# Projection lanes of a two-layer hybrid trunk: one generator per token tile, or two to three per tile

## The chip, the cores and the metric

The kernel runs as one program on the 8 cores of one Trainium2 chip. Every core works on its own share and none talks to another. The time is that of the slowest core, in microseconds on the device; lower is better.

## The reference

Two transformer layers with a gated ConvFFN, for two groups of tokens: context ("prompt") tokens and latent ("sample") tokens. The change touches only how the q, k and v projections are ordered, so the reference is cut to these.

```python
def even_mixer(h, w_in, g_qn, g_kn, g_cq, w_uq, g_ckv, w_ukv, w_out, rope, ctx):
    q_a, k_a, v_a, cq, ckv, kpe = jnp.split(h @ w_in, SPLIT_E, axis=-1)
    q_a = rmsnorm(q_a.reshape(B, T, N_HEADS_A, HEAD_DIM), g_qn)
    k_a = rmsnorm(k_a.reshape(B, T, N_KV_A, HEAD_DIM), g_kn)
    q_b = (rmsnorm(cq, g_cq) @ w_uq).reshape(B, T, N_HEADS_B, QK_NOPE + QK_ROPE)
    ckv = rmsnorm(ckv, g_ckv)
    if rope is not None:          # latent tokens only
        q_a, k_a = apply_rope(q_a, cos_a, sin_a), apply_rope(k_a, cos_a, sin_a)
        q_b_pe, kpe = ...
    ...                           # attention A (GQA), attention B (latent), w_out

def odd_mixer(h, w_in, sink, w_out, rope, ctx):
    q, k, v = jnp.split(h @ w_in, SPLIT_O, axis=-1)
    if rope is not None:
        q, k = apply_rope(q, cos_c, sin_c), apply_rope(k, cos_c, sin_c)
    ...                           # windowed GQA C, w_out

# every layer: modulation(cond, w_mod, b_mod) = silu(cond) @ w_mod + b_mod, 6 vectors
# x = x + g1 * mixer(norm(x)); x = x + g2 * conv_ffn(norm(x))
```

## The kernel before

Each core holds 512 context tokens (two sequences of 256) and 772 latent tokens (its 512 with a halo of 130 on either side), feature-major in SBUF. Tokens are projected in tiles of 128: 4 context tiles, 7 latent tiles of which the last has 4 tokens; in the odd layer 514 latent q tokens, 5 tiles of which the last has 2 tokens.

**Streams.** There is no scheduler. Instructions stand on each engine in the order in which Python emits them, and each engine works through its own in that order. A helper waits for every tracked read and write before it issues (`op` at L175, `mm_group` at L190, `dma` at L213, `mm_burst` at L154), so nearly all rows have one of these four lines.

**Lanes.** `run_lanes` (L529) takes a list of generators and a width. It keeps up to `width` of them active and goes round: one step (one `yield`) of each active lane, then the next round. A lane that ends is given the next generator of the list at the start of the next round. Each lane owns its scratch (`tmA`, `tmB`, `tmbf`, `ssb`, `scr`, `oring`) and two PSUM banks. A step is mostly one instruction. When all lanes run the same generator from the same round on, they stay aligned: each round issues the same instruction once per lane.

**The four stages that the change touches**, in the order of the program:
- `chain_p0` (L1214), 4 context tiles, width 3: per tile `even_q_side` (q of A with head norm, then cq with row norm), `even_qb` (q of B from cq) and `even_kv_side` (k, v, ckv, kpe, and four output DMAs on SP's queue). A tile has 65 steps and one that ends it, so three tiles take 66 rounds and the fourth, alone, 66 more: 132.
- `chain_sq` (L1241), 7 latent tiles, width 4: `even_q_side` and `even_qb`, both with a rotary step, `rope_tm` (L717), which is six tensor_tensor on POOL (GpSimd). 100 rounds, four tiles and then three. Rope of q A works on 128x256 halves, rope of q B on 128x128. Behind the lanes, POOL's queue has 16 loads of `winekv`, each of which waits for the one before.
- `chain_p1` (L1429), 4 context tiles, width 4, odd layer: `odd_q` in two halves of 512 columns, then `odd_kv`. 26 rounds.
- `chain_q1` (L1476), 5 latent q tiles behind 7 `chain_k1` and 4 `chain_c1` in one list of width 4: `odd_q` with rope, one half after the other. 92 rounds.

**The modulation stream.** The modulation vectors come from `w_mod` in 24 blocks of 512 columns (1 MB each in bf16, read as f32). Four are done before anything else. The other 20 are a background generator, `mod_gen` (L603): per block 1 step that issues the load on POOL's queue, 4 steps of 8 matmuls 128x2, 1 add, 3 empty steps, so 9 steps (10 for two of the blocks). It has two buffers, `wmring`, so the load of a block waits for the matmuls of the block before the last one. Each round of the stage of `chain_p0` runs one step of it (`background=True`, `pump()` at L642), and each burst of the even layer's context attention one more (32 bursts). `ensure_mod(20)` (L1232) then runs what is left to the end, behind `out_proj` and ahead of `chain_sq`. Counted from the program: 14 blocks and 4 steps of a 15th stand in the stage of `chain_p0`, 18 blocks are done when attention ends, 2 are left for `ensure_mod(20)`.

**Around it.** After context attention POOL issues the 8 loads of `woute` (`load_w`, L706), one at a time since all write one tracked buffer, then `out_proj` (64 matmuls 128x512) runs, then the rest of the stream, then the stage of `chain_sq`.

## Time and profile before

| | before |
|---|---|
| median of 2 runs | 2258.34 us (2256.75 to 2259.93) |
| the profiled execution | 2259.18 us |
| its slowest core, core 6, first to last instruction | 2258.1 us |
| spans of the eight cores | 2234.8 to 2258.1 us |
| mean granted TensorE clock | 0.790 to 0.796 |
| chain that ended last, by engine | PE 42%, DMA 16%, issue 14%, ACT 12%, DVE 11%, POOL 3% |
| even layer: context lanes, context attention | 129 to 262 us, 262 to 327 us |
| loads of `woute`, `out_proj` | 324 to 359 us, 359 to 377 us |
| latent q-side lanes (`chain_sq`), loads of `winekv` | 377 to 503 us, 499 to 552 us |
| odd layer: context lanes (`chain_p1`) | 1527 to 1553 us |
| odd layer: latent lanes (`chain_k1`, `chain_c1`, `chain_q1`) | 1632 to 1727 us |

A row of the timeline gives the start, the length, the engine, the source line of the helper, the operation, output and inputs, and in brackets how long the engine was idle before it and what ended that wait. Rows of equal kind that follow each other are merged: "x24" is 24 instructions, and the length goes from the first start to the last end.

### The profile page before, as it was taken

What the parts mean: (1) busy time and instruction counts of PE and PEld (TensorE: products, weight loads), DVE (VectorE), ACT (ScalarE), POOL (GpSimd) and SP (SyncE); (2) the same over time, 40 slices, a digit from 0 to 9 for tenths busy, and PEclk for the clock granted to TensorE, in tenths of its full rate; (3) what the DMA queues carried; (4) which work ended last, traced back from release to release, by engine and by line L of the source; (5) the groups of instructions that cost most, each with busy time, mean ns of one, the idle gap of its engine ahead of it and who ended that gap; (6) DMA issues with size and microseconds to landing.
All of it is one profiled execution on the core that took longest, in us unless ns stands there. A gap on an engine that the chain in (4) does not pass through costs nothing.

```text
span 2258.1 us, 32211 instructions; the slowest of 8 cores (2234.8 to 2258.1 us)
## 1 busy us (share of the span) xinstructions
PE 1399.3 (62%) x8965; PEld 818.7 (36%) x8997; DVE 835.1 (37%) x1698; ACT 969.5 (43%) x2348; POOL 235.9 (10%) x535
## 2 busy tenths in 40 slices
PE   3125454332233787798949997946444666899793
PEld 2013322211222333343426664523222444666462
DVE  1312133122332233655456663121322444666313
ACT  3212450332352787366554442026724883444204
POOL 0011100431312000000000000000063000000000
PEclk7556557665666899789979998977576988999897
DMA  7479913012111000000223332330001001233231
GB/s 157 60 103 143 148 19 58 1 54 55 38 38 25 6 1 1 1 1 1 38 45 57 57 57 39 54 52 16 18 16 24 15 3 27 49 66 58 48 65 75
DMA packets 55957, 100.99 MB, mean 45 GB/s; under 512 B 4836, under 2 KB 37476, under 8 KB 55784
## 3 DMA queue, kind: packets, MB, share of 16 engines
q0 software_dynamic: 42816, 75.31, 21.5%
q1 hardware_dynamic: 12968, 23.62, 3.2%
q8 instruction: 79, 1.29, 0.2%
q14 instruction: 94, 0.77, 0.1%
HBM read 168.39 MB, written 5.83 MB: 77 GB/s over the span
## 4 chain that ended last, share of the span: by engine, by line
PE 42%; DMA 16%; issue 14%; ACT 12%; DVE 11%; POOL 3%; ACTq 1%; DVEq 0%; SPq 0%; POOLq 0%
PE bank L190 28%; ACT arena L175 12%; PE bank L154 11%; DVE arena L175 11%; DMA arena<-w_mod 5%; DMA arena<-w_in_e 4%; POOL arena L175 3%; DMA arena<-w_out_e 3%; PE bank L175 3%; DMA arena<-w_in_o 1%; DMA arena<-xs 1%; DMA arena<-w_down_r 1%; ACTq L110 1%; DVEq L110 0%; DMA arena<-cb_ckv 0%
## 5 line engine op out<-in xcount | busy, mean ns | idle before, releaser
L190 PE MATMUL bank<-arena 128*128 128x256 bf16 (+10 forms) x6186 | 903.6, 299 | 426.2 <-DMA arena<-w_in_e 91.1
L190 PEld LDWEIGHTS bank<-arena 128*128 128x128 bf16 (+1 forms) x6218 | 556.2, 102 | 765.4 <-issue 564.6
L175 ACT ACTIVATE arena<-bank 128x386 bf16<-128x386 f32 (+4 forms) x1150 | 426.3, 498 | 298.7 <-PE bank L190 179.5
L175 ACT ACTIVATE arena<-arena 128x1 f32<-128x1 f32 (+15 forms) x556 | 283.5, 525 | 546.7 <-DVE arena L175 385.0
L154 PE MATMUL bank<-arena 128*128 128x386 bf16 (+4 forms) x2112 | 405.5, 331 | 121.0 <-ACT arena L175 67.0
L175 DVE SCALAR_TENSOR_TENSOR arena<-bank,arena 128x255 f32<-128x255 f32 (+5 forms) x479 | 257.4, 538 | 294.7 <-PE bank L190 240.6
L154 PEld LDWEIGHTS bank<-arena 128*128 128x128 bf16 (+2 forms) x2112 | 191.2, 106 | 331.5 <-issue 275.9
L175 PE MATMUL bank<-arena 128*128 128x128 bf16 (+3 forms) x667 | 103.6, 297 | 304.2 <-DVE arena L175 145.4
L175 PEld LDWEIGHTS bank<-arena 128*128 128x128 bf16 (+3 forms) x667 | 74.7, 145 | 334.8 <-issue 327.5
L175 ACT ACTIVATE arena<-bank,arena 128x256 f32<-128x256 f32 (+6 forms) x318 | 162.9, 539 | 56.4 <-PE bank L190 40.5
L175 DVE TENSOR_TENSOR arena<-arena 110x257 bf16<-110x257 bf16 (+7 forms) x291 | 130.4, 475 | 137.7 <-ACT arena L175 134.6
L175 POOL TENSOR_TENSOR arena<-arena 128x64 f32<-128x64 f32 (+5 forms) x378 | 147.4, 425 | 242.9 <-ACT arena L175 186.9
L175 ACT COPY arena<-bank 128x256 bf16<-128x256 bf16 (+16 forms) x183 | 70.8, 411 | 223.9 <-PE bank L175 169.5
L175 DVE TENSOR_TENSOR arena<-bank,arena 64x256 bf16<-64x256 f32 (+5 forms) x183 | 74.4, 410 | 189.7 <-PE bank L190 79.4
L175 DVE RECIPROCAL arena<-bank 64x386 f32<-64x386 f32 x32 | 82.4, 2574 | 154.3 <-PE bank L154 148.1
L175 DVE COPY arena<-bank 128x256 bf16<-128x256 bf16 (+9 forms) x108 | 40.0, 389 | 243.4 <-PE bank L175 203.6
L175 DVE TENSOR_TENSOR arena<-arena,bank 128x256 bf16<-128x256 f32 (+2 forms) x176 | 80.2, 456 | 127.8 <-ACT arena L175 106.9
L213 POOL DMA_DIRECT2D arena<-w_up_r x44 | 23.3, 529 | 553.1 <-PE bank L190 451.0
L175 DVE CAST arena<-bank 128x128 bf16<-128x128 f32 (+1 forms) x132 | 55.5, 421 | 34.8 <-PE bank L190 21.4
L175 ACT CAST arena<-arena 128x128 bf16<-128x128 f32 (+5 forms) x60 | 25.9, 476 | 95.0 <-POOL arena L175 74.7
L213 POOL DMA_DIRECT2D arena<-w_out_e x16 | 8.5, 531 | 458.5 <-PE bank L154 357.1
L175 DVE TENSOR_REDUCE arena<-arena 128x2 f32<-128x128 f32 (+2 forms) x31 | 13.0, 427 | 108.2 <-ACT arena L175 108.2
(24 smaller groups left out, 198.9 us busy)
## 6 DMA issues: line engine op xcount, KB each, us to landing
arena<-w_mod POOLq DMA_DIRECT2D x24, 1024.0 KB, 11.8
arena<-w_up_r POOLq DMA_DIRECT2D x44, 512.0 KB, 5.2
arena<-w_down_r POOLq DMA_DIRECT2D x16, 704.0 KB, 6.2
arena<-xf SPq DMA_DIRECT2D x16, 512.0 KB, 5.3
arena<-w_out_e POOLq DMA_DIRECT2D x16, 256.0 KB, 3.7
arena<-xs SPq DMA_DIRECT2D x6, 512.0 KB, 5.3
arena<-w_in_e POOLq DMA_DIRECT2D x8, 360.0 KB, 4.5
arena<-w_in_o POOLq DMA_DIRECT2D x8, 320.0 KB, 4.2
```

Of the source, the lines that this page charges most:

```text
L110: eng.h.wait_ge(sem, val)
L154: ins = self.nc.tensor.matmul(out, l, r, start=st_, stop=sp_)
L175: ins = fn(*args, **kw)
L190: ins = self.nc.tensor.matmul(out, l, r, start=(i == 0), stop=(i == n - 1))
L213: ins = q.h.dma_start(out=out, in_=in_)
```

## The change

The chains are cut into generators of their own, and the lists of generators are written so that different kinds stand next to each other. Nothing is computed in another way, and the number of instructions is the same. `chain_p0` becomes three per tile, `chain_sq` two, `chain_p1` three, `chain_q1` two.

```diff
-        def even_q_side(hT_ap, h_t, t0, n, QaT, cqnT, tok_off, ropeA=None):
+        def even_qa(hT_ap, h_t, t0, n, QaT, tok_off, ropeA=None):
             bk, bt = proj_tm(hT_ap, h_t, t0, n, wine, 0, 512)
...
+
+        def even_cq(hT_ap, h_t, t0, n, cqnT, tok_off):
             bk, bt = proj_tm(hT_ap, h_t, t0, n, wine, 768, 1152)
...
-        def chain_p0(ti, t0, n, QaT=QaT, cqnT=cqnT, QbT=QbT, KaT2=KaT2, Va=Va, ckvnT=ckvnT, kpeT2=kpeT2):
-            yield from even_q_side(hTp.ap, hTp.t(), t0, n, QaT, cqnT, t0)
+        def chain_p0a(ti, t0, n, QaT=QaT):
+            yield from even_qa(hTp.ap, hTp.t(), t0, n, QaT, t0)
+
+        def chain_p0b(ti, t0, n, cqnT=cqnT, QbT=QbT):
+            yield from even_cq(hTp.ap, hTp.t(), t0, n, cqnT, t0)
             yield from even_qb(cqnT, t0, n, QbT)
+
+        def chain_p0c(ti, t0, n, KaT2=KaT2, Va=Va, ckvnT=ckvnT, kpeT2=kpeT2):
             yield from even_kv_side(("proj", hTp.ap, hTp.t(), t0, wine, 512, 1152), n, KaT2, Va, ckvnT, kpeT2, t0, ti, outs=t0)
-        run_lanes([chain_p0(ti, t0, n) for ti, (t0, n) in enumerate(ttiles(TP))], background=True)
+        gl_ = []
+        for ti, (t0, n) in enumerate(ttiles(TP)):
+            gl_ += [chain_p0b(ti, t0, n), chain_p0a(ti, t0, n), chain_p0c(ti, t0, n)]
+        run_lanes(gl_, background=True)
...
-            run_lanes([chain_sq(ti, t0, n) for ti, (t0, n) in enumerate(ttiles(TS))], width=4)
+            gl_ = []
+            for ti, (t0, n) in enumerate(ttiles(TS)):
+                gl_ += [chain_sqb(ti, t0, n), chain_sqa(ti, t0, n)]
+            run_lanes(gl_, width=4)
...
-        run_lanes([chain_p1(ti, t0, n) for ti, (t0, n) in enumerate(ttiles(TP))], width=4)
+        gl_ = []
+        for ti, (t0, n) in enumerate(ttiles(TP)):
+            gl_ += [chain_p1q(ti, t0, n, 0), chain_p1q(ti, t0, n, 1), chain_p1k(ti, t0, n)]
+        run_lanes(gl_, width=4)
...
             run_lanes(width=4, gens=[chain_k1(jt) for jt in range(NK1T)] + [chain_c1(ti) for ti in range(4)] +
-                      [chain_q1(ti, q0, n) for ti, (q0, n) in enumerate(ttiles(TQ1))])
+                      [chain_q1(ti, q0, n, hf) for ti, (q0, n) in enumerate(ttiles(TQ1)) for hf in (0, 1)])
```

Counted from the two programs, the rounds of the four stages go from 132 to 106, from 100 to 102, from 26 to 29 and from 92 to 78. The step counts of one generator with its ending step: q A 20 (14 in the context stage, without rope), cq with q B 31 (24 in the context stage), k/v side 30.

On PE, between the last context attention of the even layer (the row 128x256) and the first latent projections. `128x512 x64` is `out_proj`, `128x2` are blocks of `w_mod`, 32 matmuls each. Before:

```order
L190 MATMUL bank<-arena 64x512 x2
L154 MATMUL bank<-arena 128x256 x18
L190 MATMUL bank<-arena 128x512 x64
L190 MATMUL bank<-arena 128x2 x64
L190 MATMUL bank<-arena 128x512 x32
L175 MATMUL bank<-arena 128x128 x16
```

and with the change:

```order
L190 MATMUL bank<-arena 64x512 x2
L154 MATMUL bank<-arena 128x256 x18
L190 MATMUL bank<-arena 128x512 x64
L190 MATMUL bank<-arena 128x2 x160
L190 MATMUL bank<-arena 128x384 x8
L190 MATMUL bank<-arena 128x512 x8
```

Behind `out_proj` stand 5 blocks in place of 2, and the first projections alternate between cq (128x384) and q A (128x512).

On POOL, the loads of `w_mod` around those of `w_out_e`, and the ropes of the latent lanes behind them (128x256 belongs to q A, 128x128 and 128x8x16 to q B):

```order
-L213 DMA arena<-w_mod 128x8x512 x18
+L213 DMA arena<-w_mod 128x8x512 x16
 L213 DMA arena<-w_out_e 128x1024 x8
-L213 DMA arena<-w_mod 128x8x512 x2
-L175 TENSOR_TENSOR arena<-arena 128x256 x24
-L175 TENSOR_TENSOR arena<-arena 128x128 x16
-L175 TENSOR_TENSOR arena<-arena 128x8x16 x8
+L213 DMA arena<-w_mod 128x8x512 x4
+L175 TENSOR_TENSOR arena<-arena 128x256 x12
+L175 TENSOR_TENSOR arena<-arena 128x128 x8
+L175 TENSOR_TENSOR arena<-arena 128x8x16 x4
+L175 TENSOR_TENSOR arena<-arena 128x256 x6
```

Two loads of `w_mod` move behind those of `w_out_e`, and the ropes come in groups of 12 and 6 in place of 24.

On ACT, the beginning of the latent lanes. Before:

```order
L175 ACTIVATE arena<-bank 128x512 x4
L175 ACTIVATE arena<-arena 128x8 x8
L175 CAST arena<-arena 128x512 x4
L175 COPY arena<-bank 64x4x128 x4
L175 ACTIVATE arena<-bank 128x384 x4
```

and with the change:

```order
L175 ACTIVATE arena<-arena 128x8 x2
L175 COPY arena<-bank 128x3x128
L175 COPY arena<-bank 128x384 x3
L175 CAST arena<-arena 128x512
L175 COPY arena<-bank 128x384
L175 CAST arena<-arena 128x512
L175 COPY arena<-bank 64x4x128 x2
L175 CAST arena<-arena 128x768 x2
```

The cast 128x512, which waits for a rope of q A, stood behind and ahead of the same work of the other lanes; now copies of the cq/q B lanes stand between and behind the two casts.

## Rows read from the trace of the kernel before

**Rows 1.** Busy time of each engine, share of the span, instructions: the page.
```profile
PE 1399.3 (62%) x8965; PEld 818.7 (36%) x8997; DVE 835.1 (37%) x1698; ACT 969.5 (43%) x2348; POOL 235.9 (10%) x535
```

**Rows 2.** Windows: busy time by engine, granted clock, DMA share, GB/s.
```profile
core 6: us, PE busy (x) PEld busy (x) DVE busy (x) ACT busy (x) POOL busy (x), PEclk, DMA share, GB/s
141.00:262.00 121.00, 52.01 (x687) 35.58 (x688) 22.24 (x80) 27.08 (x87) 14.38 (x17) 0.60 1.02 146
...
324.00:359.00 35.00, 1.17 (x4) 0.34 (x6) 1.25 (x3) 2.90 (x8) 5.75 (x10) 0.50 0.45 65
...
395.00:450.00 55.00, 20.85 (x117) 13.01 (x119) 10.41 (x25) 17.84 (x42) 27.89 (x48) 0.63 0.00 1
450.00:503.00 53.00, 22.95 (x110) 10.83 (x108) 10.50 (x23) 16.48 (x43) 21.99 (x38) 0.72 0.17 56
```

**Rows 3.** Groups by form, PE, 141 to 262 us: count | busy us, mean ns | idle before.
```profile
L190 PE MATMUL bank<-arena 128*128 128x2 bf16 x480 | 17.3, 166 | 58.9 <-DMA arena<-w_mod 56.5 <-DVE arena L175 2.5
```

**Rows 4.** Timeline of PE, even-layer context lanes: start, us, what, [idle before].
```profile
154.28 0.99 PE L190 MATMUL bank<-arena 128*128 128x2 bf16 x32 [18.16 <-DMA arena<-w_mod]
...
238.61 4.64 PE L190 MATMUL bank<-arena 128*128 128x2 bf16 x48 [3.92 <-DMA arena<-w_mod]
...
260.86 0.35 PE L190 MATMUL bank<-arena 128*128 128x2 bf16 x8 [4.25 <-DMA arena<-w_mod]
```

**Rows 5.** Timeline of POOL, attention to out_proj.
```profile
323.71 0.55 POOL L213 DMA_DIRECT2D arena<-w_out_e  x1 [47.67 <-ACT arena L175]
...
355.40 1.78 POOL L213 DMA_DIRECT2D arena<-w_mod  x2 [0.34 <-issue]
```

**Rows 6.** Timeline, the first four w_mod blocks with nothing beside them.
```profile
35.16 1.93 POOL L213 DMA_DIRECT2D arena<-w_mod  x2 [32.76 <-PE bank L175]
...
47.73 0.99 PE L190 MATMUL bank<-arena 128*128 128x2 bf16 x32 [13.32 <-DMA arena<-w_mod]
...
54.81 0.99 PE L190 MATMUL bank<-arena 128*128 128x2 bf16 x32 [6.09 <-DMA arena<-w_mod]
...
60.53 0.99 PE L190 MATMUL bank<-arena 128*128 128x2 bf16 x32 [4.73 <-DMA arena<-w_mod]
```

**Rows 7.** Timeline of PE, out_proj and the blocks behind it.
```profile
359.34 17.07 PE L190 MATMUL bank<-arena 128*128 128x512 bf16 x94 [33.07 <-DMA arena<-w_out_e]
376.83 1.39 PE L190 MATMUL bank<-arena 128*128 128x2 bf16 x33 [0.42 <-DVE arena L175]
```

**Rows 8.** Timeline of DVE at the start of the latent q-side lanes.
```profile
386.12 5.21 DVE L175 MEMSET arena<- 32x6176 bf16 x1 [1.34 <-ACT arena L175]
...
396.13 3.57 DVE L175 TENSOR_TENSOR arena<-arena 128x512 f32<-128x512 f32 x4
```

**Rows 9.** Timeline of POOL through the latent q-side lanes.
```profile
397.02 17.76 POOL L175 TENSOR_TENSOR arena<-arena 128x256 f32<-128x256 f32 x24 [39.85 <-DVE arena L175]
434.03 10.18 POOL L175 TENSOR_TENSOR arena<-arena 128x128 f32<-128x128 f32 x24 [19.25 <-ACT arena L175]
459.01 13.23 POOL L175 TENSOR_TENSOR arena<-arena 128x256 f32<-128x256 f32 x18 [14.80 <-DVE arena L175]
488.92 7.74 POOL L175 TENSOR_TENSOR arena<-arena 128x128 f32<-128x128 f32 x18 [16.67 <-ACT arena L175]
499.00 0.62 POOL L213 DMA_DIRECT2D arena<-w_in_e  x1 [2.35 <-PE bank L175]
```

**Rows 10.** Timeline of POOL, the last odd-layer q tile.
```profile
1710.26 4.53 POOL L175 TENSOR_TENSOR arena<-arena 2x256 f32<-2x256 f32 x6 [5.61 <-ACT arena L175]
1720.24 4.52 POOL L175 TENSOR_TENSOR arena<-arena 2x256 f32<-2x256 f32 x6 [5.45 <-ACT arena L175]
```

**Rows 11.** Timeline of PE, odd layer: context lanes' start and end, last q tile.
```profile
1527.43 9.21 PE L190 MATMUL bank<-arena 128*128 128x512 bf16 x32 [31.52 <-DMA arena<-w_in_o]
...
1552.74 0.87 PE L154 MATMUL bank<-arena 128*128 128x256 bf16 x6 [0.50 <-DVE arena L175]
...
1726.71 1.50 PE L154 MATMUL bank<-arena 128*110 128x257 bf16 x6 [0.74 <-DVE arena L175]
```

20 lines of the change are left out of this document (12 added, 8 removed).

## The prediction

> **What bounds the kernel now.** I read the page's totals first: no engine is full, PE is busy for 62% of the span and POOL for 10% [rows 1]. So the question is what each of the four changed stages waits for, and a table of windows says it. In the stage of `chain_p0` (141 to 262 us) PE works 52 of 121 us, while the DMA share is 1.02 [rows 2]. The groups by form show whom PE waits for: the small matmuls 128x2 of the modulation stream stand there 480 times, which is 15 blocks of 32, and before them PE was idle for 58.9 us, 56.5 of them for `w_mod` [rows 3]. This stage runs at the pace of the `w_mod` loads: the first block's matmuls start at 154.28, the 15th block's at 260.86 [rows 4], 106.6 us for 14 blocks or 7.6 us a block.
>
> The stage of `chain_sq` is another kind. No DMA runs, and PE (21 and 23 us), ACT (18 and 16) and POOL (28 and 22) are all about half idle in the two windows of 55 and 53 us [rows 2]. POOL's timeline shows why: the ropes come in four groups, 17.76 + 10.18 + 13.23 + 7.74 = 48.9 us, with gaps of 19.25, 14.80 and 16.67 us, together 50.7 [rows 9]. The four lanes are aligned: all rope, then all do something else while POOL waits. POOL's last rope ends at 488.92 + 7.74 = 496.7, and the first load for the next stage follows at 499.00 [rows 9].
>
> **The change part by part.** The sum is made against the profiled execution, 2259.2 us (span 2258.1 and 1.1 around it), 0.9 above the median of 2258.3.
>
> *Context lanes of the even layer.* 132 rounds become 106, and each round carries one step of the stream. 132 steps are 14 blocks and 4 steps; 106 steps are 11 blocks and 6 steps, that is the matmuls of 12 blocks in place of 15. While the loads set the pace, the stage ends with the matmuls of the 12th block, which before start at the latest at 238.61 (that row starts with them [rows 4]); 260.9 − 238.6 = 22.3, less a few steps behind them: **−21 us**. Are the loads still the pace? Without its waits for `w_mod` the stage before took 121 − 56.5 = 64.5 us for 132 rounds. The same work in 106 rounds is 0.6 us a round, so nine rounds cost 5.5 us, under the 7.6 of a load. Yes, with some room.
>
> *Attention, loads of `woute`, `out_proj`.* The 32 pumps of attention now cover blocks 12 to 15 and issue the load of the 16th. Nothing there waits for `w_mod` before. It all moves 21 us earlier as it is: 0.
>
> *What is left of the stream.* Behind `out_proj` stand 5 blocks in place of 2, as the rows of PE's order show. Before, POOL issued both loads at 355.40, right behind the last load of `w_out_e` [rows 5], `out_proj` (359.34 to 376.4) covered them, and PE went on at 376.83 after 0.42 us [rows 7]. Now the 16th block has landed long before, the 17th can be issued at that place, but the 18th needs the buffer of the 16th, whose matmuls stand on PE behind the whole of `out_proj`. So the 18th and 19th are issued only as it ends, and the 20th when the 18th is used. The same pattern stands at the start of the kernel: two loads issued at 35.16, used at 47.73 and 54.81, and the next at 60.53 [rows 6]. That is 25.4 us for three blocks, and 1 us for their matmuls: **+26 us**, with PE, DVE and POOL idle. Queued behind the wait on PE are the first projections of `chain_sq`, and on DVE the two memsets of 5.2 us that end at 391.3 before any of the lanes' DVE work [rows 8]; all of it is late by the same 26. PE's clock will have dropped in that idle time, as it stands at 0.50 (1.2 GHz) in the window of the `woute` loads [rows 2]; four slow projections still fit ahead of the end of the memsets, so I add nothing.
>
> So this half gains 21 and gives back 26: the total of 20 blocks is the same, and three of them move from a place where they were hidden behind lane work to one where nothing hides them.
>
> *Latent q-side lanes.* 100 rounds become 102, so rounds say nothing; what counts is what a round costs. I walk through POOL, on the clock of before, with 0.74 us a rope instruction of q A (17.76 / 24) and 0.42 for q B (10.18 / 24) [rows 9]. The first two q A lanes start rope at about 395.5 (two lanes of DVE work ahead of it and not four, before it was 397.0) and take 12 x 0.74 = 8.9, to 404.4. In that time the two q B lanes pass norm, transposes and both projections, which wait for nothing on POOL, and only their last copies stand behind the casts that wait for the ropes. Their 12 ropes follow at once, to 409.5. Then both q A lanes are at their end and a new one of each kind starts; a q A lane needs a projection, square, reduce, rstd and two multiplies before its rope. The gap of 14.80 held these for three lanes in step, with the end of the lanes ahead of them [rows 9]; for one lane I take half, 7 us: the first true gap. From there on one lane of each kind arrives at a time, at rounds 26, 33, 37, 44, 53, 57, 64, 68, 77 and 84, with 4.4 us of POOL work for a q A and 2.6 for a q B. Their gaps I put at 0 to 4.6 us each, some 15 together. So the ropes end near 395.5 + 48.9 + 7 + 15 = 466.4, and since the lane that sits on dynamic scratch has then ended too, the loads of `winekv` start with no further wait. 499.0 − 466.4: **−33 us**. Everything behind these 16 loads, issued one after the other, moves with them.
> Bounds: POOL without a gap would end at 444.4 (−54.6); gaps as wide as before, none (0). I take a value between them, nearer the full one, since a gap of 15 to 19 us with three or four lanes in step is for the most part the same instruction once for each lane.
>
> Here the Trainium skill has a rule against the change. The row first: the four DVE multiplies 128x512 with both inputs in SBUF took 3.57 us while ropes had begun [rows 8], 0.89 each. In "SBUF — State Buffer", section "Who interferes with whom", it says that a DVE instruction with two SBUF inputs and a GpSimd one that reads SBUF exclude each other, whoever comes second waiting in full. By that rule each of the 7 multiplies, now in the middle of somebody's ropes, would hold POOL for up to its own length; by the row alone POOL's 0.74 a rope already holds what overlap there was.
>
> *Odd layer.* `chain_p1` runs from 1527.4 to the first attention at 1552.7 [rows 11] with PE nearly always busy (its first 32 matmuls alone take 9.21); 26 rounds or 29 change little: 0, at most 2 either way. In `chain_q1` the last tile has 2 tokens and costs full length: two halves one after the other, with ropes from 1710.26 and 1720.24, 10 us apart [rows 10], and attention at 1726.71 [rows 11]. Now both halves run side by side, but their 12 ropes still take 9.1 us on POOL and both projections come first: **−3 us** (0 to −10).
>
> Sum: −21 + 26 − 33 + 0 − 3 = −31. **2259.2 − 31 = 2228 us.**
>
> **The rivals.**
> *Uneven lanes hold each other up.* Engines are in order, so a cast on ACT that waits for a rope also stops the copies of the three other lanes behind it; the ACT rows of the change show just that. If this costs the latent lanes most of what alignment cost, POOL's gaps stay near 45 us and the gain is 8: 26 − 21 − 8 − 3 = −6, 2253 us. For it: each round still has four steps, and there are two more rounds. Against it: ropes of two lanes are half as long as of four.
> *The same mechanism in full, slower than before.* If mixed rounds are so much dearer that nine of them cost more than the 7.6 us of a load, which is at 0.85 us a round, the context lanes gain nothing, and with gaps as before in the latent lanes the 26 us at `ensure_mod` stand alone: 2285 us. It decides from there on, and worse rounds would add to it.
> *POOL becomes full.* Lanes find their own spacing, POOL has no gap: 26 − 21 − 54.6 − 3 = −52.6, 2207 us. For it: POOL has half of the stage's time as work, more than any other engine. Against it: the lead of a lane is long, and only four run.
> *Ropes and DVE exclude each other.* 7 multiplies of 0.89 us [rows 8] in front of ropes are up to 6 us more on POOL: 2234 us. This is what the section named above would give.
>
> **How the numbers follow.** My forecast 0.57, the exclusion 0.09, lanes holding each other up 0.14, POOL full 0.15, slower than before 0.05. About 2% is what a measurement of this kernel can tell from no change: below 2213 or above 2304. Only the full POOL and the lower edge of my own case reach below 2213: faster 0.16. Even the slower rival stays within 2%, so slower 0.02 and the same 0.82. The range goes from the full POOL, 2206, to the held-up lanes, 2250.
>
> **What would show it.** In the trace of the changed kernel: context attention of the even layer starts near 241 in place of 262; the loads of `w_out_e` start near 303; behind `out_proj`, near 356, PE is idle for three waits of about 12, 6 and 5 us for `w_mod`; the latent lanes start near 383; POOL's ropes there take 49 us in all with gaps of some 22; the first load of `winekv` is issued near 471. I am wrong if the context lanes end later than 245 (the loads are not the pace), if the 18th block is issued before `out_proj` ends, or if the ropes spread over more than 85 us.

## The result, and the profile after

Eleven runs of the changed kernel have a median of 2252.3 us, ten of the kernel before beside them 2260.9 us. The ratio is **0.996, with a 95% interval of 0.9949 to 0.9972**: about 9 us faster where 31 were forecast (2228 us, in a range from 2206 to 2250). A few executions of any of these kernels are some per cent slower than the rest (one of the eleven, 2310.4 us); ratios, intervals and profiles here are of the others alone, medians in us are of all. Where two kernels were run in different series, their ratios to before compare them better than their medians. The profiled execution has a span of 2247.2 us; the medians of the eight cores' spans are 2242.4 after and 2250.5 before, 8.1 apart.

The page's totals have hardly moved (they answer [rows 1]):

```profile
PE 1422.4 (63%) x8997; PEld 823.7 (37%) x8997; DVE 833.4 (37%) x1698; ACT 972.7 (43%) x2348; POOL 235.0 (10%) x535
```

The windows of the stages (they answer [rows 2]; core 3, same columns) show that the work moved all the same. In the context lanes PE now works 52 of 98 us and the DMA share is still 1.03; further on is a stretch of 50 us, from the last loads of `w_out_e` over `out_proj` to the end of the modulation stream, in which PE works 19.

```profile
138.00:236.00 98.00, 51.87 (x562) 34.45 (x562) 22.09 (x74) 28.73 (x86) 11.69 (x14) 0.62 1.03 146
...
325.00:375.00 50.00, 19.37 (x192) 10.32 (x192) 6.98 (x14) 0.00 (x0) 4.05 (x5) 0.67 0.66 95
...
395.00:483.00 88.00, 48.19 (x213) 22.55 (x213) 19.16 (x42) 32.64 (x78) 47.76 (x84) 0.69 0.06 18
```

PE's timeline at the end of the context lanes, and then behind `out_proj` (it answers [rows 4, 7]): attention starts at 237.38, and in place of one pair of blocks after 0.42 us there are three waits for `w_mod`. The row of `out_proj` holds 96 matmuls, its own 64 and the 32 of the first block behind it.

```profile
235.95 0.78 PE L190 MATMUL bank<-arena 128*128 128x2 bf16 x24 [5.94 <-DMA arena<-w_mod]
...
237.38 1.01 PE L154 MATMUL bank<-arena 128*128 128x256 bf16 x4 [0.28 <-DVE arena L175]
...
334.07 16.45 PE L190 MATMUL bank<-arena 128*128 128x512 bf16 x96 [32.92 <-DMA arena<-w_out_e]
350.94 0.94 PE L190 MATMUL bank<-arena 128*128 128x2 bf16 x32 [0.42 <-DVE arena L175]
362.49 0.99 PE L190 MATMUL bank<-arena 128*128 128x2 bf16 x32 [10.61 <-DMA arena<-w_mod]
370.20 0.99 PE L190 MATMUL bank<-arena 128*128 128x2 bf16 x32 [6.72 <-DMA arena<-w_mod]
375.26 9.91 PE L190 MATMUL bank<-arena 128*128 128x2 bf16 x64 [4.07 <-DMA arena<-w_mod]
```

POOL's timeline from the `w_out_e` loads on (it answers [rows 5, 9]): the 18th and 19th block are issued only as `out_proj` ends, and the ropes stand in nine groups where there were four.

```profile
299.02 0.55 POOL L213 DMA_DIRECT2D arena<-w_out_e  x1 [27.50 <-DVE arena L175]
...
328.63 0.90 POOL L213 DMA_DIRECT2D arena<-w_mod  x1
351.07 0.88 POOL L213 DMA_DIRECT2D arena<-w_mod  x1 [21.55 <-PE bank L190]
...
364.04 0.87 POOL L213 DMA_DIRECT2D arena<-w_mod  x1 [10.38 <-PE bank L190]
395.04 13.76 POOL L175 TENSOR_TENSOR arena<-arena 128x256 f32<-128x256 f32 x24 [30.13 <-DVE arena L175]
420.67 6.84 POOL L175 TENSOR_TENSOR arena<-arena 128x256 f32<-128x256 f32 x11 [11.87 <-DVE arena L175]
430.05 4.98 POOL L175 TENSOR_TENSOR arena<-arena 128x256 f32<-128x256 f32 x7 [2.54 <-DVE arena L175]
437.76 2.91 POOL L175 TENSOR_TENSOR arena<-arena 128x128 f32<-128x128 f32 x6 [2.73 <-ACT arena L175]
444.25 2.31 POOL L175 TENSOR_TENSOR arena<-arena 128x128 f32<-128x128 f32 x5 [3.58 <-ACT arena L175]
451.57 4.98 POOL L175 TENSOR_TENSOR arena<-arena 128x256 f32<-128x256 f32 x7 [5.01 <-DVE arena L175]
457.78 2.31 POOL L175 TENSOR_TENSOR arena<-arena 128x128 f32<-128x128 f32 x5 [1.23 <-ACT arena L175]
462.56 4.97 POOL L175 TENSOR_TENSOR arena<-arena 128x256 f32<-128x256 f32 x7 [2.48 <-DVE arena L175]
475.73 7.38 POOL L175 TENSOR_TENSOR arena<-arena 4x256 f32<-4x256 f32 x12 [8.20 <-DVE arena L175]
483.18 0.62 POOL L213 DMA_DIRECT2D arena<-w_in_e  x1
```

One profiled core is a poor base for 20 us. In one execution of before the first `w_out_e` load starts 172.5 to 182.3 us after the first `w_mod` load, by core, and the profiled core 6 is the 182.3. So from here on a stage is the median over the eight cores of a run, each read from that core's timelines of POOL and PE: **P**, first `w_mod` load of the context stage to first `w_out_e` load; **M**, start of `out_proj` to the last matmuls of the stream; **L**, from there to the first `winekv` load, which is the latent q-side stage with its two memsets; then `chain_p1` (**p1**) and the stage of `chain_q1` (**q1**).

```
us, median of 8 cores         P      M      L     p1     q1
before                     176.2   17.5  122.2   25.0   96.3
after                      160.6   40.2  107.7   26.3   96.3
after - before             -15.6  +22.7  -14.5   +1.3      0
forecast                     -21    +26    -33      0     -3
```

These add up to −6.1; with 1.4 us more between the first and the last issue of the `winekv` loads (52.1 against 50.7) −4.7. The run times say −9 and the core medians of the spans −8; the few us between are within what stages of different cores differ by. Two limits of these numbers matter below. In before the last two blocks stand in one row, so M ends there with the first of the two and in after with the last: about 1 us of M's rise and of L's fall is only this. And a stage differs from execution to execution: the same split lanes have an L of 107.7 here and of 105.8 to 108.0 in four other kernels below (read to the copy of `winekv` where nothing is loaded), the same whole lanes 122.2 here and 123.3 in one other.

POOL's timelines divide L further: the time up to the first rope, the stretch from the first rope to the end of the last, and in that stretch the rows of POOL's work and the gaps between them. The other kernels are those of the experiments.

```
us, median of 8 cores      to first rope   first to last   POOL rows   gaps      L
before                              20.2            99.6        49.1   50.6  122.2
after                               19.8            87.8        50.4   37.4  107.7
before, half projections            20.2            93.8        48.9   44.8  116.3
after, half projections             19.8            78.9        50.4   28.4   98.8
before, half ropes                  20.2            77.6        25.6   52.0  100.1
after, half ropes                   19.8            79.2        25.9   53.3   99.1
after, both halves                  19.8            69.3        25.9   43.4   89.1
after, other order, 102 rounds      26.2            90.8        49.4   41.5  117.3
after, other order, 93 rounds       26.0            86.4        48.0   38.4  113.3
after, casts on VectorE             19.8            88.3        51.7   36.4  108.2
after, casts on GpSimd              19.8            92.3        60.4   31.9  112.0
```

### The profile page after: what moved, and what is told of

The parts are those of the page before. It is cut to its first block, busy times and chain, and to the rows that moved or that the text cites. A ratio compares the mean times of both kernels' runs of the same rounds, so it can differ in the third digit from the quotient of the medians.

```text
span 2247.2 us, 32177 instructions; the slowest of 8 cores (2233.2 to 2247.2 us)
## 1 busy us (share of the span) xinstructions
PE 1422.4 (63%) x8997; PEld 823.7 (37%) x8997; DVE 833.4 (37%) x1698; ACT 972.7 (43%) x2348; POOL 235.0 (10%) x535
## 3 DMA queue, kind: packets, MB, share of 16 engines
q0 software_dynamic: 42816, 75.31, 21.6%
## 4 chain that ended last, share of the span: by engine, by line
PE 43%; DMA 17%; issue 13%; ACT 12%; DVE 10%; POOL 3%; ACTq 0%; DVEq 0%; SPq 0%; POOLq 0%
PE bank L190 30%; ACT arena L175 12%; PE bank L154 11%; DVE arena L175 10%; DMA arena<-w_mod 5%; DMA arena<-w_in_e 3%; POOL arena L175 3%; DMA arena<-w_out_e 3%; PE bank L175 2%; DMA arena<-w_in_o 2%; DMA arena<-xs 1%; DMA arena<-w_down_r 1%; ACTq L110 0%; DMA arena<-ca_k 0%; DVEq L110 0%
## 5 line engine op out<-in xcount | busy, mean ns | idle before, releaser
L190 PE MATMUL bank<-arena 128*128 128x256 bf16 (+10 forms) x6218 | 934.1, 304 | 419.7 <-DMA arena<-w_in_e 93.2
L190 PEld LDWEIGHTS bank<-arena 128*128 128x128 bf16 (+1 forms) x6218 | 565.8, 104 | 774.0 <-issue 577.2
L175 ACT ACTIVATE arena<-arena 128x256 f32<-128x256 f32 (+14 forms) x556 | 283.8, 525 | 541.0 <-DVE arena L175 378.6
L175 POOL TENSOR_TENSOR arena<-arena 128x64 f32<-128x64 f32 (+7 forms) x378 | 146.5, 423 | 224.9 <-ACT arena L175 161.5
L175 ACT COPY arena<-bank 128x256 bf16<-128x256 bf16 (+15 forms) x183 | 72.3, 410 | 196.0 <-PE bank L175 133.0
L175 DVE RECIPROCAL arena<-bank 64x386 f32<-64x386 f32 x32 | 82.4, 2574 | 154.0 <-PE bank L154 147.9
L175 DVE COPY arena<-bank 64x512 bf16<-64x512 bf16 (+8 forms) x108 | 40.4, 387 | 165.3 <-PE bank L175 131.0
L175 DVE CAST arena<-arena 128x256 bf16<-128x256 f32 (+2 forms) x87 | 19.9, 272 | 108.0 <-POOL arena L175 44.6
## 6 DMA issues: line engine op xcount, KB each, us to landing
arena<-w_mod POOLq DMA_DIRECT2D x24, 1024.0 KB, 11.8
```

Of the source, the lines that this page charges most:

```text
L175: ins = fn(*args, **kw)
L190: ins = self.nc.tensor.matmul(out, l, r, start=(i == 0), stop=(i == n - 1))
```

## The experiments

**The parts by themselves.** Two kernels hold one part of the change each: only the `chain_sq` hunk, or only the `chain_p0` hunk.

> The kernel before with the split of the latent q-side lanes of the even layer alone (chain_sq), everything else as before. Theory A (the stages add up, each for itself): the profile of the changed kernel has this stage 14.5 us shorter on the median core (from the last block of w_mod to the first load of winekv 107.7 for 122.2 us) and the loads of winekv 1.4 longer, and nothing else here can move, so 13 us off: about 2248. Theory B (what the changed kernel gains comes from the context lanes on the slowest core, and the latent lanes give it back elsewhere): within 4 us of before, about 2258.

Measured: 2245.4 us, ratio 0.9931 (0.9902 to 0.996). L is 105.8 us, P and M are those of before (177.9, 17.3).

> The split of the context lanes of the even layer alone (chain_p0). My prediction had -21 there and +26 for the three blocks of w_mod that are then left exposed behind out_proj. The profile of the changed kernel shows -15.6 and +22.7 on the median core. Theory A, these add up: +7 us, about 2268. Theory B, the slowest core counts: before, the cores need 172.5 to 182.3 us from the first of these loads to the end of attention and with the change 157 to 161, so the slowest core gains some 20 us and the balance is about +1: 2262.

Measured: 2266.7 us, 8 us above the median of before beside it; ratio 1.002 (0.9991 to 1.0049). P 160.9, M 39.3. So the whole gain is the latent lanes', and the context part is worth nothing or less. The latent part alone is also the better kernel by its median (2245.4 against 2252.3), though the intervals of the two ratios overlap.

**The rest of the stream moved into the latent lanes.** The call of `ensure_mod(20)` and the freeing of the ring go behind `chain_sq`'s lanes, which run with `background=True`, and the fourth lane keeps off the stream's PSUM bank.

```
         OT.free()
-        ensure_mod(20)
...
-            run_lanes(gl_, width=4)
+            run_lanes(gl_, width=4, background=True)
+            ensure_mod(20)
```

> The changed kernel, but the 5 blocks of w_mod that stand behind out_proj are run in the background of the latent q-side lanes (one step a round), where no DMA runs; lane 3 keeps to one PSUM bank, since the blocks accumulate in bank 7. If the 23 us of exposed loads are the price that the split pays (theory A), out_proj is followed at once by the first latent projections and the kernel is 18 to 23 us faster than the changed one: about 2231. If waits for w_mod on PE hold up the lanes instead (theory B), the latent stage grows by as much as ensure_mod gave: no gain, 2250.

Measured: 2263.3 us, ratio 1.0013 (0.9975 to 1.0052), 11 us behind after. From the start of `out_proj` to the first `winekv` load it takes 149.9 us, in after 40.2 + 107.7 = 147.9: the lanes have grown by what `ensure_mod` gave back, as the second theory said. PE's timeline in this kernel shows four waits for `w_mod` inside the lanes, 39.7 us together:

```profile
385.41 4.83 PE L190 MATMUL bank<-arena 128*128 128x2 bf16 x44 [14.98 <-DMA arena<-w_mod]
...
403.31 0.78 PE L190 MATMUL bank<-arena 128*128 128x2 bf16 x24 [11.06 <-DMA arena<-w_mod]
...
423.92 0.35 PE L190 MATMUL bank<-arena 128*128 128x2 bf16 x8 [10.29 <-DMA arena<-w_mod]
...
437.63 0.35 PE L190 MATMUL bank<-arena 128*128 128x2 bf16 x8 [3.32 <-DMA arena<-w_mod]
```

Its `w_mod` loads start at 374.02, 393.73, 415.29 and 429.13: they now stand in POOL's order between ropes, so a load starts late, its matmuls follow a round later, and PE waits with the four lanes behind it. A place where an engine is idle is no cover if the load's issue is queued there behind something else.

The stage is worth 2 of the 11 us. At the last `winekv` issue this kernel is 4.2 us behind after on the median core, at the start of the latent tokens' `out_proj` 13.8. Between them PE waits 35 to 38 us for `w_out_e` on all eight cores, in after at most 4.5. PE's timeline in this kernel, then in after:

```profile
1112.21 22.72 PE L190 MATMUL bank<-arena 128*128 128x386 bf16 x128 [37.05 <-DMA arena<-w_out_e]
```

```profile
1093.25 23.75 PE L190 MATMUL bank<-arena 128*128 128x386 bf16 x128 [4.22 <-DMA arena<-w_out_e]
```

In after PE is still in attention while these loads run, here attention has ended as they begin. The edit frees the ring's buffers later; that `w_out_e` gets another place in SBUF by that, and waits there for a later reader, was not followed up. So this kernel's time is no measure of the deferral, only its stage is.

**What a projection costs.** In after the latent lanes leave out 4 of 8 matmuls of each projection from the model width (q A and cq); then the same in before, as a control.

```
-            fw.mm_group(..., [... for kc in range(8)],
+            fw.mm_group(..., [... for kc in range(hpst["n"])],
...
+            hpst["n"] = 4
             run_lanes(gl_, width=4)
+            hpst["n"] = 8
```

> The changed kernel with 4 of the 8 matmuls of each projection left out in the latent q-side lanes of the even layer (the sum over the model width is cut in half there; nothing else is left out). Theory A, the pair of projections that starts each new pair of lanes sits on the chain (5.3 to 6.0 us for 16 matmuls at a granted clock of about 0.7, while the other lanes' transposes are queued behind them): about 2.8 us for each of the six pairs, so the stage goes from 107.7 to about 92 us. Theory B, casts on ACT that wait for a rope hold up the other lanes: the stage stays within 4 us of 107.7. Theory C, POOL's instruction count: no change either.

Measured: L 98.8 us, 8.9 less than after.

> Before, with 4 of the 8 matmuls left out of every q projection of the latent q-side lanes only (part of the contraction is left out). It is the control to the same edit in after, which took 8.9 us off the stage (107.7 to 98.8). Before: 122.2 us. If the projections cost the split lanes more than the whole ones (theory A: the split made the convoys of projections a new wait), before loses less than 8.9, 115 to 119. If they cost the whole lanes as much or more (four projections behind each other at each phase, exposed whole), before loses 9 to 20, 102 to 113, and the projections are no new wait but an old one that the split left in place.

Measured: L 116.3 us, 5.9 less than before. By this pair projections weigh 3.0 us more on the split lanes than on the whole ones. The same lanes differ by up to 2.2 us between executions, so that a difference is there is likely and not shown; either way it is small beside the 18.5 us that are to be explained.

**What the ropes cost.** Three of the six POOL operations of each rope are left out, in after and in before.

> After, with 3 of the 6 GpSimd operations of each rotation left out in the latent q-side lanes only (part of the rotation is left out): 42 of 84 operations, about 24 of GpSimd's 47.8 busy us in the stage. If GpSimd's own work bounds the stage (the forecast's picture: the rotations back to back, the gaps closed), the stage falls from 107.7 us by 20 to 24, to 84 to 88. If the lanes' own latency and the order on TensorE and ScalarE bound it, it falls by half of that or less, to 95 to 103.

Measured: L 99.1 us, 8.6 less than after.

> Before, with 3 of the 6 GpSimd operations of each rotation left out in the latent q-side lanes only (part of the rotation is left out). Control to the same edit in after, which took 8.6 us of about 24 busy us off the stage. Before: 122.2 us. If GpSimd's work lies in series with the other engines' work in whole lanes (four rotations behind each other while TensorE and ScalarE wait), it loses 18 to 24: 98 to 104, and the split's effect is that it hides two thirds of GpSimd's work and leaves the rest. If before loses 8 to 10 as after does, the split did not change how far GpSimd's work is covered: 112 to 114.

Measured: L 100.1 us, 22.1 less than before. Half of POOL's 48.9 us [rows 9] is 24.4: in the whole lanes 22.1 of it stood on the path, nine tenths. In after half of the groups' 50.4 us is 25.2, and 8.6 of it stand there, a third. This is the cleanest picture of what the split does: it hides two thirds of POOL's work, and not all. The gaps say the same: with the ropes halved they grow from 37.4 to 53.3 us in the split lanes, since what ran under the ropes now stands open, and in the whole lanes only from 50.6 to 52.0. (The edit also takes three steps out of each rope, 12 rounds in either kernel.)

**Both at once.**

> After, with both halvings at once in the latent q-side lanes: 4 of 8 matmuls left out of each q projection, and 3 of 6 GpSimd operations of each rotation (part of both computations is left out). Alone they took 8.9 us (107.7 to 98.8) and 8.6 us (107.7 to 99.1). If the stage is a chain that goes through one lane's steps one behind the other, so that both terms stand in it in series, they add: 89 to 92. If two resources compete and the second bounds as soon as the first is relieved, taking both gives more than the sum: 82 to 88. If a third thing (ScalarE, the number of lanes) bounds, less: 94 to 98.

Measured: L 89.1 us, 18.6 less than after; the two alone sum to 17.5. They add, so no engine becomes the bound as another is relieved. In POOL's timeline of this kernel half of the rope work is gone and the gaps are still 43.4 us; its first gap is 9.06 where after has 11.87.

```profile
415.58 2.30 POOL L175 TENSOR_TENSOR arena<-arena 128x256 f32<-128x256 f32 x3 [9.06 <-DVE arena L175]
420.72 1.48 POOL L175 TENSOR_TENSOR arena<-arena 128x128 f32<-128x128 f32 x3 [2.85 <-ACT arena L175]
```

**The order of the lanes.** First all cq/q B lanes and then all q A lanes; 102 rounds as in after. Lanes of one kind are then alone together at the start and at the end; by the step counts, three cq/q B lanes run beside q A lanes in the middle.

```
             for ti, (t0, n) in enumerate(ttiles(TS)):
                 gl_ += [chain_sqb(ti, t0, n), chain_sqa(ti, t0, n)]
+            gl_ = gl_[0::2] + gl_[1::2]
```

> After, with only the order of the 14 latent q-side lanes changed: the seven cq/q B lanes (31 rounds each) first, then the seven q A lanes (20 rounds each), not one of each kind in turn. 102 rounds by the same greedy filling of four lanes, as in after. Stage: 107.7 us in after, 122.2 in before. If what the split brought is that lanes of two kinds stand in different steps at the same time (the forecast's mechanism), lanes of one kind march in step again and most of the 14.5 us is given back: 117 to 124. If it only comes from shorter lanes that refill sooner, the stage stays at 105 to 111.

Measured: L 117.3 us, 9.6 more than after. But 6.4 of these stand ahead of the first rope (26.2 against 19.8), since four cq/q B lanes now come first and each has two stages of projections ahead of its rope; the stretch of ropes grows by 3.0, from 87.8 to 90.8. Of the 11.8 us that the split takes off that stretch, 8.8 stay in this order. So this run does not show that mixing kinds is what the split gains by; it shows 3.0 us for it, and for lanes that are kept apart only in part. Its POOL timeline does begin as before does, with 24 rope operations of one kind and then a gap of 17 us (in before 17.76 us and 19.25 [rows 9]):

```profile
400.32 10.17 POOL L175 TENSOR_TENSOR arena<-arena 128x128 f32<-128x128 f32 x24 [36.33 <-ACT arena L175]
427.48 4.57 POOL L175 TENSOR_TENSOR arena<-arena 128x256 f32<-128x256 f32 x6 [16.98 <-DVE arena L175]
```

The other order packs the lanes into fewer rounds.

```
+            bs_, as_ = gl_[0::2], gl_[1::2]
+            gl_ = bs_[:5] + [as_[0], bs_[5]] + as_[1:5] + [bs_[6]] + as_[5:]
```

> After, with only the order of the latent q-side lanes changed: five cq/q B lanes, a q A, a q B, four q A, a q B, two q A. Greedy filling of four lanes then ends after 93 rounds and not 102, since the last lanes end together. Theory C (the tail with one or two lanes left is what the forecast missed: a round costs about 107.7 / 102 = 1.06 us whatever its lanes): 98 to 100 us. Against it: the first rounds hold lanes of one kind in step, as in before, and rounds with four live lanes cost more than those with one: 106 to 112. If alignment matters most, up to 118.

Measured: L 113.3 us, with 93 rounds against 102, 5.6 us more than after. Here too four cq/q B lanes come first, and the rise stands ahead of the first rope:

```profile
405.07 10.18 POOL L175 TENSOR_TENSOR arena<-arena 128x128 f32<-128x128 f32 x24 [36.71 <-ACT arena L175]
```

The first rope comes 6.2 us later, and the stretch of ropes is 1.4 us shorter than in after. Nine rounds at 1.06 us were to save 9.5. So fewer rounds at the end save little, and the theory of the thin tail falls by the 1.4, not by the 5.6; and which lane comes first is worth 6 us by itself.

**The hold-up on ScalarE.** In after ACT waits 16.3 us in 8 pieces for POOL, with the other lanes' squares and copies queued behind. The casts behind the ropes go to VectorE, and in another kernel to GpSimd.

```
-            fw.op(act, A.copy, S.tmbf.ap[:n, 0:512], S.tmB.ap[:n, 0:512], ...)
+            fw.op(dve, V.tensor_copy, S.tmbf.ap[:n, 0:512], S.tmB.ap[:n, 0:512], ...)
```

> After (all lanes split), with one edit in the latent q-side lanes: the copy that casts the rotated q to bf16 behind each rotation goes to VectorE and no longer to ScalarE. Stage from the end of the mod stream to the first winekv load: 107.7 us in after, 122.2 in before. Theory A (projections of other lanes stand ahead of a lane's transposes on the in-order TensorE): nothing to gain here, 106 to 109 us. Theory B (a cast on ScalarE waits for the rotation, and the squares and copies of the other three lanes wait behind it in ScalarE's order): the 8 waits of ScalarE for GpSimd, 16.3 us in the stage, no longer hold the other lanes, 98 to 102 us. Against B: if VectorE's queue is held up by the same wait in its turn, nothing changes or the stage grows to 110.

Measured: L 108.2 us. This alone decides nothing, since the wait moved to DVE. The table of waits of that kernel:

```profile
DVE arena L175 <- POOL arena L175: 24.8, 9, 7.4
```

> After, with the 14 casts behind the rotations of the latent q-side lanes put on GpSimd, which has just done the rotation and so waits for nobody. The run that put them on VectorE (108.2 us against 107.7) only moved the hold-up: VectorE then waited 24.8 us in 9 pieces for GpSimd, ScalarE before 16.3 us in 8. Price here, estimated from GpSimd's rows (a 128x128 cast 0.29 us, a 128x256 product 0.74 us): 0.9 to 1.5 us a cast in place of 0.62 and 0.83 on ScalarE, some 15 us more on GpSimd, of which the half-rotation run says a third shows (8.6 of some 24): 3 to 5 us. Theory B (the queue behind a cast that waits holds the other lanes): saves more than that price, the stage falls to 98 to 105. If the hold-up costs nothing: 109 to 113.

Measured: L 112.0 us, 4.3 more than after. The casts take the same time on POOL as on ACT (groups by form, this kernel and then after):

```profile
L175 POOL CAST arena<-arena 128x768 bf16<-128x768 f32 x6 | 4.9, 822 | 0.3 <-POOL arena L175 0.3
```

```profile
L175 ACT CAST arena<-arena 128x768 bf16<-128x768 f32 x6 | 4.9, 831 | 7.4 <-POOL arena L175 7.3
```

That puts 4.9 + 0.8 + 3.6 + 0.6 = 9.9 us more on POOL and nobody waits in their place. The price estimated beforehand (0.9 to 1.5 us a cast) was too high, and yet the stage grew by four tenths of the 9.9. By the half ropes a third of POOL's time shows, which would be 3.4 us; nothing was won back on ACT. So neither run supports the theory of the held-up lanes. Both put the casts in some other engine's order, so an effect of a microsecond or two is not excluded.

**A better version, 1: no second load of what is on the chip.** Behind the latent lanes TensorE stands idle for 39.33 us in after, until the last of the `winekv` loads, issued at 534.97, has landed. PE's timeline:

```profile
537.73 9.80 PE L190 MATMUL bank<-arena 128*128 128x256 bf16 x64 [39.33 <-DMA arena<-w_in_e]
```

`winekv` is loaded in 16 small transfers, one behind the other, and holds columns that `wine` still has. On top of the latent split alone:

```
             winekv = ar.alloc("winekv", [8, 544], BF16)
-            for kc in range(8):
-                fw.dma(pool, winekv.ap[:, kc, 0:256], ...)
-                fw.dma(pool, winekv.ap[:, kc, 256:544], ...)
+            fw.op(dve, V.tensor_copy, winekv.ap[:, :, 0:256], wine.ap[:, :, 512:768], ...)
+            fw.op(act, A.copy, winekv.ap[:, :, 256:544], wine.ap[:, :, 1152:1440], ...)
+            wine.free()
```

> The latent split alone (2245.4 us, 0.9931 of before), and winekv is copied from wine, which still holds the same columns on the chip, by one VectorE and one ScalarE copy, and not loaded again by 16 transfers from DRAM. In after TensorE waits 39.3 us for these transfers (498.4 to 537.7) with nothing else to do. If no other work waits there: 40 us less, about 2205, ratio 0.975. If the copies (2,048 and 2,304 elements a partition) or the loads of xf behind them take 5 to 10 us of it: 2210 to 2215. If the stage behind is bounded by something that had been hidden by the loads: 2225 or more.

Measured: 2211.7 us, ratio 0.9792 (0.9761 to 0.9823), 34 us under the split alone by the medians and 31 by the ratios. The copies take 0.69 us on DVE and 2.11 on ACT:

```profile
483.06 0.69 DVE L175 COPY arena<-arena 128x2048 bf16<-128x2048 bf16 x1
```

```profile
483.84 2.11 ACT L175 COPY arena<-arena 128x2304 bf16<-128x2304 bf16 x1 [0.49 <-DVE arena L175]
```

What is missing to the 40 shows at the head of the next stage, where the lanes' first transposes now wait 16.18 us, in after 8.51 us: 39.33 less the 7.67 is 31.7. ACT waits 6.29 us for `xf` there. PE's and ACT's timelines:

```profile
499.21 0.26 PE L175 MATMUL bank<-arena 128*128 128x128 bf16 x1 [16.18 <-DVE arena L175]
```

```profile
492.24 1.06 ACT L175 ACTIVATE arena<-arena 128x1024 bf16<-128x1024 f32 x1 [6.29 <-DMA arena<-xf]
```

**A better version, 2: three `w_mod` buffers,** with and without the context split, on top of that.

```
-        wmring = [ar.alloc("wmod%d" % i, [8, 512], BF16) for i in range(2)]
+        wmring = [ar.alloc("wmod%d" % i, [8, 512], BF16) for i in range(3)]
```

> The latent split, the on-chip copy of winekv, the split of the prefix lanes as in after, and a third w_mod buffer. In after the split of the prefix lanes took 15.6 us off the time to the first w_out_e load and gave 22.7 us back behind out_proj, where TensorE waited 10.6, 6.7 and 4.1 us for w_mod. Theory D (it is given back because the stream is only two blocks deep, so that from 299 us on no transfer of w_mod runs until out_proj frees a buffer): with a third buffer the waits behind out_proj shrink by one block, about 8 to 11 us, and it gains 6 to 10 us against the same kernel without the prefix split. Theory E (the stream's transfers bound the whole stretch from 138 to 376 us, whatever stands where): no gain against the same kernel without the prefix split, within 4 us.

> The same without the split of the prefix lanes: the latent split, the on-chip copy of winekv (2211.7 us, 0.9792 of before) and a third w_mod buffer. Theory D: the two blocks that are left behind out_proj (2 waits, 17.3 us in all from out_proj's start) shrink to one, 4 to 8 us, 2204 to 2208. Theory E: no gain, 2210 to 2213.

Measured: with the context split 2202.3 us, ratio 0.9759 (0.9743 to 0.9774); without it **2201.3 us, ratio 0.9753 (0.9736 to 0.9771)**, the best of all. P and M are 151.5 and 32.2 with the split, 173.1 and 17.0 without. The split gains 21.6 before the loads of `w_out_e` and gives back 15.2 behind `out_proj`, and the stream ends at 356.4 against 360.6: 4 us on the median core, none in the measured time. Theory D had asked for 6 to 10. PE's timeline with the split shows two waits left of three:

```profile
356.27 0.99 PE L190 MATMUL bank<-arena 128*128 128x2 bf16 x32 [7.40 <-DMA arena<-w_mod]
361.34 8.33 PE L190 MATMUL bank<-arena 128*128 128x2 bf16 x63 [4.08 <-DMA arena<-w_mod]
```

So faster lanes mostly move blocks from one side of `out_proj` to the other, at two buffers or three. The third buffer without the split brought 10 us (2211.7 to 2201.3, from two series of runs; 9 by the ratios), where neither theory had that much. It is not won where theory D looked for it: M is 17.0 against 17.3 with two buffers, and P 173.1 against 178.9. What it brings with the context split was not measured, as no kernel has the split, the copies and two buffers. All kernels with three buffers wait longer for the `w_out_e` of the latent tokens: 15.7 us on core 3 of the best one, 4.22 in after. That wait is the next to look at.

> The latent split, the on-chip copy of winekv, three w_mod buffers (2201.3 us, 0.9753 of before), and the casts behind the rotations on GpSimd. Theory B: 2192 to 2199. If the hold-up costs nothing: 2202 to 2206.

Measured: 2210.6 us, ratio 0.9777 (0.9756 to 0.9798); against the same kernel with its casts on ACT that is 5 us more by the ratios. On the best version, too, POOL is no place for them. Its L, read to the copy of `winekv`, is 114.7 against 107.6, a rise of 7.1 where after's was 4.3; why it is larger was not followed up.

## Why the prediction was wrong, point by point

**What bounds the kernel: right.** The context lanes run at the pace of `w_mod`: DMA share 1.03, and PE's waits for it between 138 and 236 us still 34.9 us in after. In the latent lanes no engine is full.

**Context lanes, −21: right in kind, mis-sized on the median core.** Attention starts at 237.4 (forecast near 241), the `w_out_e` loads at 299.0 (near 303), and 16 of the stream's 20 blocks have then been issued, 15 of them used. From profiled core to profiled core the loads start 24.7 us earlier than at 323.71 [rows 5]; on the median core P is 15.6 shorter, because the profiled core of before was the slowest in just this stage. The −21 was read there and set against a whole whose other cores had less to gain. Over all kernels with two buffers P is 156.5 to 160.9 with the split (ten of them) and 174.7 to 178.9 without (five), medians 18 apart.

**What is left of the stream, +26: right.** The 18th block is issued at `out_proj`'s end; PE waits 10.6, 6.7 and 4.1 us, forecast about 12, 6 and 5. On the median core +22.7. With the term before it that is +7 in place of +5, or +5 with the 18 us of all kernels; the runs with this part alone say 1.002 (0.9991 to 1.0049).

**Latent lanes, −33: the step that failed.** Here are 18.5 of the 22 us that the forecast is off. The walk through POOL was right up to its first gap: 24 operations in 13.76 us, from 395.04 to 408.8, forecast 395.5 to 409.5. Then it put that gap at 7 us, "half" of 14.80, and all later ones together at 15. They are 11.87 and 25.8 us, and the ropes spread over 88.1 us, more than the 85 that the prediction named as a sign of being wrong. The clause that failed is that a gap with three or four lanes in step "is for the most part the same instruction once for each lane". With lanes arriving in ones and twos 37.4 of 50.6 us of gaps are left, and with the other order 41.5.

What the first gap is made of can be read from the chain of waits through it. Before, 14.80 us, then after, 11.87:

```profile
446.29 3.30 PE bank L175 x29
...
449.80 5.24 PE bank L190 x23
```

```profile
409.27 0.83 ACT arena L175
...
410.55 5.80 PE bank L190 x16
```

Casts and transposes of the lanes ahead took 5.6 us before and take 1.8 after: that part was one instruction for each lane, and it shrank. Squares, root and multiplies up to the rope are one lane's way in both, 4.0 us and 4.3. The projections did not shrink either, 5.24 us and 5.80, although three lanes' stood there and now two lanes' (one cq of 128x384, one q A of 128x512). The windows around them (columns as in [rows 2], core 6 before and core 3 after) show at what clock TensorE ran, 1.00 and then 0.53, that is the higher level (2.4 GHz) and nearly the lower (1.2):

```profile
449.80:455.00 5.20, 5.20 (x23) 1.97 (x22) 1.88 (x4) 1.88 (x4) 0.00 (x0) 1.00 0.00 0
```

```profile
410.50:416.40 5.90, 5.90 (x21) 2.54 (x19) 0.00 (x0) 0.00 (x0) 0.00 (x0) 0.53 0.01 3
```

Before, 3.3 us of transposes stood right ahead of the projections; after, TensorE had been idle for 3.90 us and then done two single transposes of 0.31. At the 0.23 us that a 128x512 matmul took in the first of these windows and the 0.19 of the 128x384 ones at 417.3 to 423.4 us (32 in 6.10 us at 0.86), the 16 would take some 3.3 us, which is an estimate; so 2.5 us of this gap are the clock. The forecast halved the projections with the rest and gave the clock nothing. No run sets the clock, so how much of the other gaps it makes stays open.

The halvings say that all the gaps together are made in this way, of everything on the path. Half the projections take 8.9 us off the stage and 9.0 off the gaps, half the ropes 8.6 off the stage, both 18.6. So does the chain of waits from 376 to 483 us:

```profile
by line: issue 25.6%; PE bank L190 24.3%; POOL arena L175 17.0%; DVE arena L175 16.3%; ACT arena L175 12.4%; PE bank L175 3.1%; DVEq L110 0.6%; ACTq L110 0.4%; POOLq L110 0.4%
```

PE holds 27.4%, the next engine 17. Four lanes with a long serial way each did not fill POOL in any of the three orders that were run; more than four lanes were not tried. What the split did gain is shown by the half ropes: two thirds of POOL's work now runs under other work. Whether it needs different kinds side by side for that, as the forecast said, or only shorter lanes that begin at different times, is not shown: 8.8 of the 11.8 us stayed when the kinds were mostly kept apart.

**Odd layer.** `chain_p1` came out at +1.3 (forecast 0, at most 2 either way). `chain_q1` came out at 0, forecast −3. The last tile's two halves do run their ropes side by side, but they come behind both projections, 16 matmuls in 5.72 us, and the first rope waits 5.69 (they answer [rows 10, 11]):

```profile
1701.99 5.72 PE L190 MATMUL bank<-arena 128*2 128x512 bf16 x16
```

```profile
1706.43 0.73 POOL L175 TENSOR_TENSOR arena<-arena 2x256 f32<-2x256 f32 x1 [5.69 <-ACT arena L175]
1708.58 7.63 POOL L175 TENSOR_TENSOR arena<-arena 2x256 f32<-2x256 f32 x11 [1.41 <-ACT arena L175]
```

**The rivals.** "Uneven lanes hold each other up" gave 2253 us and was nearest to the number, by luck as far as is shown: neither run that took the casts' wait off ACT gained anything. Its gaps near 45 us are 37.6. "POOL becomes full" fell; halving its work would then have taken some 25 us, not 8.6. "Ropes and DVE exclude each other" fell as a cost: the DVE multiplies with both inputs in SBUF take 0.689 us in after and took 0.860 in before, and the 128x256 ropes 0.739 against 0.779. Groups by form of DVE, after and then before:

```profile
L175 DVE TENSOR_TENSOR arena<-arena 128x512 f32<-128x512 f32 x5 | 3.4, 689 | 0.5 <-DVE arena L175 0.5
```

```profile
L175 DVE TENSOR_TENSOR arena<-arena 128x512 f32<-128x512 f32 x6 | 4.8, 860 | 0.0
```

The rule of the Trainium skill ("SBUF — State Buffer", "Who interferes with whom") is not against these rows, since the longer times stand where multiplies of several lanes fall into ropes; but in the split lanes both are shorter, so if it is the reason, it spoke for this change and not against it. "Slower than before" fell too: the loads stayed the pace.

## What to carry to other kernels

Before a gap is credited to lanes in step, halve one piece of work inside it, in both kernels: where halves of different engines add up, the gap is a chain through all of them, and finer lanes shorten only the part in which lanes did the same thing at the same time. Look at the granted clock inside the gap too: the projections of two lanes took as long as those of three. Work that is paced by loads must be followed to where it goes; here every block that the faster lanes no longer covered came back behind `out_proj`. A change of order should be compared by stretches and not by its stage alone; both orders tried here lost 6 us before the first rope. And a wait for a load deserves the question whether its data is already on the chip: two copies, 2.8 us together, brought over 30 us, more than three times what the reordering did.

## What the runs showed of the hardware

A bf16 copy from SBUF to SBUF of 2,048 elements a partition took 0.69 us on VectorE, 2,304 elements 2.11 us on ScalarE: 0.34 against 0.92 ns an element. A cast from f32 to bf16 of 768 elements took 0.82 us on GpSimd and 0.83 on ScalarE, while GpSimd's product of 256 elements takes 0.74: a cast cost no more there than on ScalarE, a product of two inputs about 2.7 times as much for each element (2.9 against 1.07 ns).
